# Streaming encoder layer: the relative bias of attention is added by VectorE in f32 with the row extreme, instead of by bf16 products on TensorE

### What does this kernel compute?

```python
def band_attention(q, k, v, rel, valid, rel_bias):
    bias = rel_bias[:, jnp.clip(rel, -REL_CLIP, REL_CLIP) + REL_CLIP]     # REL_CLIP = 128
    s = jnp.einsum('...qhd,...khd->...hqk', q, k).astype(jnp.float32) * (HEAD_DIM ** -0.5)
    s = s + bias.astype(jnp.float32)
    if valid is not None:
        s = jnp.where(valid, s, -1e30)
    pr = jax.nn.softmax(s, axis=-1).astype(v.dtype)
    return jnp.einsum('...hqk,...khd->...qhd', pr, v)
...
x = x + merge_out(yc, ya, norm_conv, norm_att, w_out)      # rmsnorm of both branches @ W_out
x = x + sigmoid(rmsnorm(x) @ W_g) * (p @ W_p)              # per_layer_embed
```

### Which lines change?

The bias products leave the scores. VectorE reads the far 384 columns of both heads in one reduction (`fm`), then adds the f32 table `BT` to the near 256 columns of each head in the instruction that also finds the row extreme, and writes the sum back to PSUM. Queries are scaled by -4 in place of 4, so the extreme is a minimum and the exponential has scale -1. The table for the streams (`rel_sample`) is loaded for block 32. `y32` has one buffer instead of two, and the junk output of the attention's square goes to `yb`. The small constants are loaded on the queue of ScalarE instead of SyncE. All target times of the planner and some of its assumed durations are new, so the orders of all engines differ.

```diff
-MASK = -1.0e30
+MASK = 1.0e30
...
-PERIOD = 25.63
+PERIOD = 25.8
...
-TAKES = {"X": 0.45, "P": 1.79, "S": 0.56, ...
+TAKES = {"X": 0.45, "P": 1.79, "S": 0.4, ...
...
-        work["y", n, 0] = [("e", n, 7), ("V", n, 3), ("sa", n, 0), ("ys", n - 2, 0), ("sqa", n - 1, 0)]
-        work["sqa", n, 0] = [("y", n, 0), ("ys", n - 1, 0) if n >= GROUP else ("X", 3, 0)]
+        work["y", n, 0] = [("e", n, 7), ("V", n, 3), ("sa", n, 0), ("ys", n - 1, 0), ("sqa", n - 1, 0)]
+        work["sqa", n, 0] = [("y", n, 0), ("Ty", n - 1, 0)]
...
-        T = sbt("T", [128, 4, 2, 192], BF16)
+        BT = sbt("BT", [128, 8, 256], F32)
...
-        y32 = sbt("y32", [128, 2, 512], F32)
+        y32 = sbt("y32", [128, 512], F32)
...
             def scores(n, j):
...
-                    for w in range(2):
-                        for p, a, b in ((0, 384, 512), (64, 512, 640), (0, 512, 576), (64, 448, 512)):
-                            for e in range(2):
-                                if a >= keys_from(n):
-                                    t, r = a - 384 - p, slice(64 * e, 64 * e + 64)
-                                    i = T_.matmul(scores_ps[p:p + 64, e, a:b], lhsT=both[r], rhs=T[r, j, w, t:t + b - a], start=False, stop=(w == 1), skip_group_check=True, tile_position=(64 * e, p))
...
-                junk = xsb[:, 1, 0:512] if n < GROUP else y32[:, (n + 1) % 2].bitcast(BF16)[:, 0:512]
-                S_.activation(out=junk, in_=y32[:, n % 2], func=AF.Square, accum_out=st[:, n % 2, 8:9]).then_inc(s_sqa, 1)
+                ACT.wait_ge(s_yT, 16 * n)
+                S_.activation(out=yb[:], in_=y32[:], func=AF.Square, accum_out=st[:, n % 2, 8:9]).then_inc(s_sqa, 1)
...
-            def row_max(n, h):
+            def row_least(n, h):
+
                 j, e = h // 2, h % 2
+                lo = keys_from(n)
                 DVE.wait_ge(s_S, 4 * n + j + 1)
                 DVE.wait_ge(s_exp, 8 * n + h - 16)
-                V_.tensor_reduce(out=nm[:, n % 2, h:h + 1], in_=scores_ps[:, e, keys_from(n):640], axis=mybir.AxisListType.X, op=ALU.max, negate=True).then_inc(s_max, 1)
+                if n == 0:
+                    DVE.wait_ge(s_tab2, 1)
+                if n == SAMPLE:
+                    DVE.wait_ge(s_tabs2, j + 1)
+                if lo < 384:
+                    if e == 0:
+                        V_.tensor_reduce(out=fm, in_=scores_ps[:, :, lo:384], axis=mybir.AxisListType.X, op=ALU.min).then_inc(s_far, 1)
+                    DVE.wait_ge(s_far, 4 * (n - 2) + j + 1)
+                a = max(lo, 384)
+                V_.tensor_tensor_reduce(out=scores_ps[:, e, a:640], in0=scores_ps[:, e, a:640], in1=BT[:, h, a - 384:256], scale=1.0, scalar=fm[:, e:e + 1] if lo < 384 else 3.0e38,
+                                        op0=ALU.add, op1=ALU.min, accum_out=nm[:, n % 2, h:h + 1]).then_inc(s_max, 1)
...
             def attention_out(n):
...
-                DVE.wait_ge(s_ys, n - 1)
+                DVE.wait_ge(s_ys, n)
```

More of the change, by code:

```diff
@@ new lines @@
+PERIOD = 25.8
+LOOK = {"PE": 0.03, "ACT": 0.0, "DVE": 0.0, "POOL": 0.26, "SP": 0.66}
+EARLY = {"PE": 58.17, "ACT": 60.0, "DVE": 53.56, "POOL": 30.01, "SP": 10.14}
+STEADY = {"x": 14.38, "sqx": 32.41, "rx": -86.72, "scx": -69.48, "Tx": -3.83, "Pk": 32.78, "k": -66.21, "Pq": 39.66, "q": 80.3, "Ph": 40.59, "h": 86.99, "Pc": 15.77, "Pv": 42.95, "u": 75.27, "taps": -6.76, "hist": -163.68, "S": 0.98, "Pa": 43.32, "Pb": 44.09, "a": 44.01, "v": 14.02, "sa": 1.61, "m": -39.95, "Pz": -127.37, "m1": 74.18, "e": 113.85, "e1": 44.06, "z": 116.93, "TQ": -84.91, "b": 90.47, "S1": -163.47, "sz": 59.28, "m2": 116.03, "sqc": 51.54, "m3": -53.14, "e2": -199.51, "V": 58.64, "pT": 96.53, "e3": -32.18, "TQ1": -58.18, "S2": -50.88, "m4": 69.22, "m5": 43.41, "e4": 73.82, "e5": 42.71, "V1": -2.89, "TQ2": 21.97, "S3": -227.5, "st": -1.62, "m6": 105.91, "m7": -112.73, "e6": -46.0, "rd": 76.13, "e7": -92.76, "V2": 71.27, "TQ3": 76.24, "V3": -47.9, "y": 35.5, "sqa": -281.01, "rr": -120.24, "ys": 117.71, "Ty": -75.51, "wo": -12.17, "wo1": -9.56, "m11": 118.82, "sqm": -25.8, "rm": -51.01, "scm": 102.1, "Tm": 84.73, "g": -4.46, "p": 1.22, "g1": 45.83, "t": 8.12, "gm": -93.62, "p1": 53.41, "gx": 91.61, "t1": 153.74, "gm1": -150.83, "gx1": 124.35, "sqf": 17.61, "rf": 86.23, "fin": 108.79, "ystore": 42.47}
@@ L77 @@
 WARM = 16
 LOADER = "SP"
-TAKES = {"X": 0.45, "P": 1.79, "S": 0.56, "V": 0.29, "st": 0.16, "wo": 1.73, "g": 1.73, "p": 0.43,
+TAKES = {"X": 0.45, "P": 1.79, "S": 0.4, "V": 0.29, "st": 0.16, "wo": 1.73, "g": 1.73, "p": 0.43,
          "sqx": 1.04, "scx": 1.04, "q": 0.48, "k": 0.48, "a": 0.48, "h": 0.48, "z": 0.48, "vf": 0.48, "sqc": 0.52, "sqa": 0.61, "e": 0.77, "sqm": 1.04, "scm": 1.04, "t": 0.48, "sqf": 1.04,
[1 row of a table removed]
[1 row of a table added]
          "rx": 0.8, "hist": 0.15, "rr": 1.2, "rm": 0.8, "gx": 1.27, "rf": 0.8, "pT": 0.63, "gf": 2.9, "ck": 0.6, "cv": 0.6,
[1 row of a table removed]
[1 row of a table added]
@@ L89 @@
 SLOW = (25.0, 1.25), (90.0, 1.02)
-TRANSFER = {"L": 3.2, "gain": 1.6, "rel": 1.2, "x": 1.6, "Tx": 1.3, "TQ": 1.6, "Ty": 0.6, "Tm": 1.3, "ystore": 1.6, "ko": 0.8, "vo": 0.8, "co": 0.3, "pT": 0.5, "ck": 0.9, "cv": 0.9}
+TRANSFER = {"L": 3.2, "gain": 3.2, "rel": 2.6, "rs": 1.0, "x": 1.6, "Tx": 1.3, "TQ": 1.6, "Ty": 0.6, "Tm": 1.3, "ystore": 1.6, "ko": 1.1, "vo": 1.1, "co": 0.3, "pT": 0.5, "ck": 1.2, "cv": 1.2}
 BEFORE = {"Tx": 0.95, "TQ": 0.95, "Ty": 0.95, "Tm": 0.95}
@@ L95 @@
 LATER = 1.2
+HEAVY = "x", "L", "ystore", "pT", "ck", "cv", "ko", "vo"
 ENGINE = {}
-for _e, _names in (("PE", "X P S V st wo g p"), ("ACT", "sqx scx q k a h z vf sqc sqa e sqm scm t sqf"), ("DVE", "xT mask sm tab v sa u taps b sz m y rd ys m1 gm fin"),
-                   ("POOL", "rx hist rr rm gx rf pT gf ck cv"), ("SP", "x Tx TQ Ty Tm ystore ko vo co")):
+for _e, _names in (("PE", "X P S V st wo g p"), ("ACT", "sqx scx q k a h z vf sqc sqa e sqm scm t sqf"), ("DVE", "xT mask sm tab ts v sa u taps b sz m y rd ys m1 gm fin"),
+                   ("POOL", "rx hist rr rm gx rf pT gf ck cv"), ("SP", "x Tx TQ Ty Tm ystore ko vo co rs")):
     for _n in _names.split():
@@ L122, in takes @@
     t = TAKES.get(what, 0.5)
+    if what == "m":
+        near = 0.2 if n == 0 else 0.36
+        return near if j % 2 or n < 2 else near + 0.2 + 256 * min(n - 1, 3) / 960
     if what == "W":
@@ L126, in takes @@
         return 1.73
-    if n < GROUP and what in ("S", "V", "e", "m", "TQ"):
-        least = {"S": 0.33, "V": 0.0, "e": 0.35, "m": 0.1, "TQ": 0.3}[what]
+    if n < GROUP and what in ("S", "V", "e", "TQ"):
+        least = {"S": 0.17, "V": 0.0, "e": 0.35, "TQ": 0.3}[what]
         return least + (t - least) * (n + 1) / 5
     if n == SAMPLE and what in ("S", "V"):
-        return {"S": 0.75, "V": 0.73}[what]
+        return {"S": 0.5, "V": 0.73}[what]
     return t
@@ L137, in transfer @@
     t = TRANSFER[u[0]]
-    return t * (u[1] + 1) / 5 if u[0] == "TQ" and u[1] < GROUP else t
+    if u[0] == "x" and u[1] < 4:
+        return 2.1
+    return 0.7 + 0.9 * (u[1] + 1) / 5 if u[0] == "TQ" and u[1] < GROUP else t
 def follows():
@@ L196, in follows @@
         for j in range(4):
-            work["S", n, j] = [("e", n, 2 * j - 1) if j else ("e", n - 1, 7), ("q", n, 0), ("k", n, 0), ("tab", 0, 0), ("mask", 0, 0)]
+            work["S", n, j] = [("e", n, 2 * j - 1) if j else ("e", n - 1, 7), ("q", n, 0), ("k", n, 0), ("mask", 0, 0)]
             work["V", n, j] = [("TQ", n, j), ("v", n, 0), ("V", n, j - 1) if j else ("y", n - 1, 0)]
@@ L203, in follows @@
             for h in (2 * j, 2 * j + 1):
-                work["m", n, h] = [("S", n, j)]
+                work["m", n, h] = [("S", n, j), ("tab", 0, 0) if n < SAMPLE else ("ts", 0, j)]
                 work["e", n, h] = [("m", n, h), ("TQ", n - (j < 2), (j - 2) % 4)]
@@ L216, in follows @@
             work[what, n, 0].append((what, n - 1, 0))
+    for j in range(4):
+        work["rs", 0, j] = [("m", SAMPLE - 1, 2 * j + 1)]
+        work["ts", 0, j] = [("rs", 0, j)]
     work["sm", 0, 0] = [("e", SAMPLE - 1, 7)]
@@ L263, in make_plan @@
     orders, end, start, turns, uses, dues = {e: [] for e in free}, {}, {}, [], [], {u: due(u) for u in work}
-    rings, coming, left, clock, last = {"SP": [], "ACT": [], "POOL": []}, [], {}, 0.0, None
+    rings, coming, left, clock, last = {"SP": [], "ACT": [], "POOL": []}, [], {}, 0.0, {"SP": 0.0, "ACT": 0.0, "POOL": 0.0}
     def landed(u, t):
@@ L287, in transfers @@
                 u = r.pop(0)
-                behind = [x[0] for x in rings.values() if x and x[0][0] in ("x", "L", "ystore")] or [c for c in coming if c[0] < t + 0.5 and c[1][0] in ("x", "L", "ystore")]
-                landed(u, t + AFTER.get(u[0], 1.2) + (LATER if behind and u[0] in ("TQ", "Tx", "Tm", "Ty") else 0.0))
+                behind = [x[0] for x in rings.values() if x and x[0][0] in HEAVY] or [c for c in coming if c[0] < t + 0.8 and c[1][0] in HEAVY]
```

(143 more changed lines are left out.)

5 lines of the change are left out of this document (1 added, 4 removed), and 30 rows, old and new, of tables (EDGE, TAKES).

### What did one profiled run look like?

How to read it: one execution, slowest core, us unless ns; L and a number is a source line. 1 busy time by engine, 2 the same in 40 slices (tenths; PEclk the granted TensorE clock), 3 DMA queues, 4 the chain that set the end, 5 groups by cost and what they waited for, 6 DMA issues and landing times.

```text
span 947.2 us, 33893 instructions; the slowest of 8 cores (937.2 to 947.2 us)
## 1 busy us (share of the span) xinstructions
PE 876.2 (92%) x12992; PEld 622.0 (66%) x12992; DVE 647.8 (68%) x1263; ACT 588.5 (62%) x1175; POOL 243.5 (26%) x435
## 2 busy tenths in 40 slices
PE   2878999999999999999999999999999999998974
PEld 1766756676676677777776677777777766675631
DVE  3477677667677677777777767777777767677732
ACT  3665667566676666666666676666666666665532
POOL 2100123222332322222223332222222222221523
PEclk7799999999999999999999999999999999999987
DMA  9999767667688866777677686665566795757962
GB/s 271 308 325 263 185 106 128 121 119 127 105 139 105 139 121 130 122 127 119 132 133 133 126 149 106 124 128 115 118 133 127 120 158 131 144 77 145 134 96 78
DMA packets 271151, 134.22 MB, mean 142 GB/s; under 512 B 249360, under 2 KB 257808, under 8 KB 267792
## 3 DMA queue, kind: packets, MB, share of 16 engines
q1 hardware_dynamic: 261632, 125.69, 65.0%
q0 software_dynamic: 9360, 6.36, 6.3%
HBM read 57.22 MB, written 19.94 MB: 81 GB/s over the span
## 4 chain that ended last, share of the span: by engine, by line
PE 72%; DMA 13%; DVE 5%; issue 3%; ACT 3%; POOL 1%; SPq 1%; DVEq 0%; ACTq 0%; POOLq 0%
PE bk L597 28%; PE bk L693 10%; PE bk L592 10%; DMA PT<-Pe 6%; PE bk L680 6%; PE bk L683 6%; PE scores L632 4%; PE pv L660 3%; PE bk L703 2%; DMA late<-late 2%; PE scores L640 2%; DMA VC<-wa 2%; DMA xr<-xa 1%; ACT Pe L818 1%; DVE nm L990 1%
## 5 line engine op out<-in xcount | busy, mean ns | idle before, releaser
L597 PE MATMUL bk<-xsT,Win 128*128 128x128 bf16 x6336 | 382.7, 220 | 8.9 <-DVE Win L894 5.5
L597 PEld LDWEIGHTS bk<-xsT,Win 128*128 128x128 bf16 x6336 | 361.7, 98 | 20.3 <-issue 10.5
L818 ACT ACTIVATE Pe<-scores,nm 128x640 bf16<-128x640 f32 (+4 forms) x264 | 199.0, 757 | 126.8 <-DVE nm L990 116.7
L990 DVE TENSOR_REDUCE nm<-scores 128x1 f32<-128x640 f32 (+4 forms) x264 | 196.5, 775 | 37.1 <-PE scores L640 35.6
L693 PE MATMUL bk<-Wg,late 128*128 128x512 bf16 x528 | 127.2, 384 | 6.5 <-DMA late<-late 5.9
L592 PE MATMUL bk<-Win,xsT 128*128 128x512 bf16 x528 | 125.3, 383 | 0.4 <-DVE u L947 0.2
L1133 POOL TENSOR_TENSOR xr<-xr,gt 128x512 f32<-128x512 f32 x66 | 83.8, 1270 | 82.1 <-DVE gt L1034 80.7
L1099 POOL TENSOR_TENSOR st<-st,cst 128x1 f32<-128x1 f32 x99 | 21.2, 214 | 270.9 <-ACT late L824 125.5
L1034 DVE SCALAR_TENSOR_TENSOR gt<-gt,bk 128x512 f32<-128x512 f32 x66 | 44.9, 682 | 65.2 <-ACT gt L835 63.4
L693 PEld LDWEIGHTS bk<-Wg,late 128*128 128x128 bf16 x528 | 49.6, 99 | 60.6 <-issue 11.9
L1022 DVE SCALAR_TENSOR_TENSOR xr<-bk,st,xr 128x512 f32<-128x512 f32 x66 | 49.4, 748 | 52.2 <-PE bk L683 52.2
(11 more groups left out here) (122 smaller groups left out, 1080.0 us busy)
## 6 DMA issues: line engine op xcount, KB each, us to landing
xr<-xa SPq DMA_DIRECT2D x33, 512.0 KB, 4.4
ya<-xr SPq DMA_DIRECT2D x33, 512.0 KB, 3.2
Wg<-wa SPq DMA_DIRECT2D x8, 1024.0 KB, 17.4
Wout<-wa SPq DMA_DIRECT2D x6, 1024.0 KB, 15.4
KC<-wa SPq DMA_DIRECT2D x6, 1024.0 KB, 14.0
VC<-wa SPq DMA_DIRECT2D x5, 1024.0 KB, 14.3
pT<-pa POOLq DMA_DIRECT2D x33, 64.0 KB, 3.7
PT<-Pe SPq DMA_TRANSPOSE x132, 3.8
```

Of the source, the lines that this page charges most:

```text
L597: i = T_.matmul(bank[:, 128 * j:128 * j + 128], lhsT=Win[:, d, f:f + 128], rhs=X[:, d, :], start=(d == 0), stop=(d == 7), skip_group_check ...
L818: S_.activation(out=Pe[:, j % 2, lo // 128:5, e, :], in_=scores_ps[:, e, lo:640].rearrange("p (b k) -> p b k", k=128), func=AF.Exp, bias=n ...
L990: V_.tensor_reduce(out=nm[:, n % 2, h:h + 1], in_=scores_ps[:, e, keys_from(n):640], axis=mybir.AxisListType.X, op=ALU.max, negate=True).t ...
```

### What were the times without the change?

| | |
|---|---|
| time, median of 3 runs | 946.44 us (943.44 to 947.56) |
| the profiled execution: its own time, its span | 948.32 us, 947.2 us |
| TensorE busy | 876.2 us, 92% of the span |
| VectorE busy | 647.8 us, 68% |
| ScalarE busy | 588.5 us, 62% |
| GpSimd busy | 243.5 us, 26% |
| chain that ended last | PE 72%, DMA 13%, DVE 5%, issue 3%, ACT 3% |

### What was expected?

The prediction took TensorE to bound the kernel where the change acts. From 946.4 us it took 26 us for removed bias products and added 5 us of waits, giving 926 us, range 913 to 944 us.

### Faster or slower?

The edit cost 3.4% of the run time.

The kernel after takes 980.37 us (979.54 to 981.19, 4 runs) beside 947.0 us for the kernel before on the same chip: 1.0339 times its time, 95% interval 1.031 to 1.0369. It is 33 us slower, where 926 us were forecast.

What follows compares the result with a forecast made beforehand.

Steps and rivals of the forecast that it cites:

- the 5 us put down for waits: Whole run: with VectorE at about 79% busy in shorter blocks, some 5 us given back as waits of TensorE.
- the 26 us put down as TensorE's gain: Blocks 4 to 31, 112 head pairs: removed bias products save 0.20 to 0.27 us each, 22 to 30 us in all.
- TensorE bounds the kernel in the middle: Between 400 and 600 us: TensorE busy throughout, so less work there shortens the run if VectorE and transposes keep pace.
- a delay of 0.6 us: Each head pair: the first exponential, and the transpose after it, come about 0.6 us later.
- VectorE's own added time: Each head pair: 1.87 us against 1.63 us, 0.24 us more, 27 us in all, not on the path by itself.
- The rival that the prediction named: Fused add costs twice the estimate, VectorE over 3 us more per block, about 960 us; slower by over 0.5% given 0.09.
- the drain of the small-tile products: Bias group of each pair: part of its 0.27 us may be drain that stays, hence 0.20 to 0.27 us saved.
- The single y buffer: Attention of each block: one y buffer adds a wait, given no size of its own.

### Why was the prediction wrong?

The kernel after is 33 us slower, where 20 us less were forecast. Two causes lie behind it, and each was measured alone: moving the bias to VectorE makes the first row extreme of each head pair late (in the orders of the kernel before, the new work cost 28 us in all, and a late extreme alone 30 us over a kernel without the bias), and the new orders of the engines cost 27 us with the old work. They don't add up: taking back the orders alone saves 4 us of the kernel after (980.4 to 976.1), taking back the work alone 5 us (to 975.2). The steps that failed are the 5 us put down for waits, the 26 us put down as TensorE's gain, and the orders, put at nothing. Below, "old orders" are those of the kernel before and "new orders" those of the kernel after.

**TensorE bounds the kernel in the middle: right, but taken for too much.** TensorE was busy for 200 of 200 us in the middle of the kernel before. But a busy engine doesn't say how close the next chain is. The scores of one head pair, their row extreme on VectorE, two exponentials on ScalarE and the next scores form a ring, for there is one place for scores in PSUM. In the kernel without the bias in the old orders the ring had about 0.7 us to spare at one place of each block, read in one block.

**The main cause of the work's loss: the first row extreme of a pair comes later.** The prediction saw a delay of 0.6 us and gave it 5 us in all. Measured, the first exponential starts 1.79 us after the row step began in place of 0.97 us. With such a delay alone (one reduction over both heads, VectorE no busier, no bias anywhere, old orders; the first exponential starts after 1.63 us) the kernel took 965.3 us against 935.5 us: 30 us, the largest single part, 23 us of it between blocks 10 and 31. TensorE's idle time between 300 and 700 us rose from 1.1 to 18.2 us, and 9.8 us of that are scores waiting for the exponentials. In the new orders the ring isn't where TensorE waits most: between 300 and 700 us of the kernel after the scores wait for 0.7 us only, and the product with V waits for its transposed exponentials for 7.8 of 16.8 idle us (3.5 of 6.3 us with the plain row extreme and no bias). That these waits too come from the late extreme fits the order of the steps, but no run shows it. There the whole added step of VectorE costs 17.5 us (980.4 us, and 962.9 us with the plain row extreme and no bias).

**VectorE's own added time was mis-sized, but matters less.** The estimate was 0.24 us a pair, 1.87 us in place of 1.63 us. A pair's step now lasts 2.04 us from begin to end in place of 1.55 us, 0.49 us more. The pieces were well estimated: the far reduction takes 0.953 us (0.95 us forecast), and the two fused adds with their accumulator reads of 0.142 us, which overlap the adds in part, take 0.95 us from the first start to the last end (0.92 us forecast). What the sum lacked is 0.14 us between them, in which the first add waits for the far result, and 0.08 us by which two row maxima back to back overlap today. An idle reduction of 0.48 us behind the pair, whose result nobody waits for, cost 7.3 us: TensorE then waited 6.4 us, in 16 places between 300 and 700 us, for a PSUM bank that VectorE reads later. The Trainium skill, "VectorE: DVE Perf Modes", section "The perf-mode tier table (the rule you actually need)", says that a `tensor_reduce` runs in the slowest mode whatever its types and place. For f32 the traces agree: 320 columns from SBUF took 0.476 us, between 0.416 us for 256 and 0.550 us for 384 from PSUM. No run has a reduction of another type.

**The rival that the prediction named failed in its condition.** The prediction's way to a slower kernel was a fused add at twice its estimate of 0.46 us, over 3 us more of VectorE a block, and 960 us. The add takes 0.49 us, 0.55 us to the end of its accumulator's read, and VectorE's steps grow by 4 x 0.49, about 2 us a block; the time went past 960 us for the reasons above.

**The gain of TensorE was mis-sized by half.** The prediction took 26 us for the removed products. Taken out by themselves they gave 13.1 us in the old orders (948.6 to 935.5) and 12.3 us in the new. The step that failed is taking 0.20 to 0.27 us a pair, read from the start of the bias group to the next start (0.28 us), as time given back, in all 112 pairs. Over some 77 pairs in the middle (core 3, medians), a pair's scores held TensorE for 0.546 us before and for 0.374 us without the products, from their start to the start of the next full-size work: 0.17 us saved, below the lower bound. The key group alone held TensorE for 0.27 us when another small-tile group followed, so 0.10 us is paid when full-size work follows. The prediction had named such a part, the drain of the small-tile products, and gave it 0.07 us at most. The Trainium skill, "TensorEngine Tiling (Array Packing)", Key Properties, says that a change of tiling mode drains TensorE; the 0.10 us fits that, but no run separates the change of tile from other reasons. Of the 4 x 0.17 = 0.69 us a block, 0.44 us showed in the block time (25.81 to 25.37 us between blocks 10 and 26). Most of the rest went into one short wait of each block, 0.2 us, for the PSUM bank that VectorE's `xr` step reads (16 places and 3.4 us between 300 and 700 us, start to start). The sum itself was also off by a little: 946.4 - 26 + 5 is 925.4, not 926.

**The new orders were not priced at all.** The diff had them, and the prediction's sum has no term for them. With the old work and the new orders the kernel took 975.2 us against 948.6 us. Part of the loss is at the ends: in the order of SyncE the input of block 0 stands behind the table, weight chunks and the inputs of blocks 1 to 4, and ScalarE casts its first six weight chunks before it touches block 0. The issues of SyncE, before and then after, both on core 3:

```profile
1.52 1.36 SPq L1187 DMA_DIRECT2D xr<-xa  x3
2.92 0.66 SPq L1186 DMA_DIRECT2D sml<-small  x1
3.62 0.50 SPq L1187 DMA_DIRECT2D xr<-xa  x1
```

```profile
2.45 2.25 SPq L1241 DMA_DIRECT2D BT<-rel  x2
4.75 4.69 SPq L537 DMA_DIRECT2D Wg<-wa  x1
9.48 1.98 SPq L537 DMA_DIRECT2D Wout<-wa  x1
11.50 2.89 SPq L1195 DMA_DIRECT2D xr<-xa  x4
```

Block 0 was issued at 3.62 us and is now the last of the four issues that begin at 11.50 us. ScalarE's first step on it began at 14.82 us and now begins at 31.81 us, both times released by the load. TensorE's first transposes waited 11.7 us in the first 60 us of the kernel before and 24.9 us in the kernel after, and 23.3 us with the old work in the new orders. By block 0's convolution product most of that has been made up: it comes 3 to 5 us later. At the other end the gate of the last blocks waited 4.0 us for its transposed input before, and 12.0 us after. Here are those waits for the old work in the new orders, which shows that they come from the orders:

```profile
PE scores L591 <- ACT xsb L770: 23.3, 1, 23.3
...
PE bk L707 <- DMA late<-late: 14.9, 3, 8.1
```

**Why the whole is 33 us and not 28 + 27.** The new orders were planned with the longer row step: with the add on VectorE they run blocks 10 to 31 in 551.8 us where the old orders need 562.8 us. So they take back part of what the work costs and lose it again at the start, before block 10 and in the tail. By the old orders the sum is: products -13, late extreme +30, VectorE's occupation +7, about 3 not explained, orders +4, in all 31 to 32 us. Measured are 32 us over the 948.6 us of the kernel before that ran beside these variants, and 33 us over the 947.0 us that ran beside the kernel after. By the other way round it is: products -13, orders +27, VectorE's added step +17.5. Which cause weighs more depends on the way; no single one gives the 33 us.

**The single y buffer was named as an added wait.** Alone, in the old orders and without the bias, it cost nothing: 935.5 us with it and without.

What stays open is which units of the new orders lose the 8 to 9 us between blocks 4 and 10, and the 5 us between blocks 10 and 31, with the old work. The traces place the loss, and no run took it apart. Nor did a run put the start or the tail of the orders back alone. The late extreme was tried alone in the old orders only.

### What carries over to other kernels?

Before work is moved from the busiest engine to one with idle time, follow the ring that the moved work lies on, from one use of a single buffer to the next, and read its slack in one block: a first extreme that came 0.66 us later, on a ring with 0.7 us to spare, cost 30 us in 32 blocks, for the steps behind the pair ahead came later as well; 0.48 us more work that nobody waited for cost 7. Price a group of small products from the start of the group ahead of it to the start of the work behind it, and leave in what is paid anyway when full-size work follows small tiles. And when a change brings new work and a new order, run each with the other's old half: here each alone lost 27 to 28 us, and the two together 32.
